# A norm between two blocks kept as scales, and the last gate by blocks, in a four-layer fp32 kernel

### Which function is being tuned?

```python
def first_block(x, ...):
    h = x
    for l in range(DEPTH):
        ...                                   # gMLP or chunk attention
        h = h + conv_ffn(rmsnorm(h, f_norm_g[l]), ...)
    return rmsnorm(h, final_norm_g)           # "fin1"

def second_block(x, p, ...):
    h = x
    for i in range(DEPTH):
        hn = rmsnorm_2(h, attn_norm[i])       # "at_norm0"
        mix = sb_rwkv_mixer(hn, ...) if i % 2 == 0 else mla_mixer(hn, ...)
        h = h + mix
        h = h + conv_glu(rmsnorm_2(h, ffn_norm[i]), ...)
        e = rmsnorm_2(p[i] @ ple_w_proj[i], ple_norm[i])
        gate = jax.nn.sigmoid(rmsnorm_2(h, ple_gate_norm[i]) @ ple_w_gate[i])
        h = h + gate * e
    return rmsnorm_2(h, final_norm)           # "fin2"
```

### What does the change do?

The seam's norm is no longer applied before the hybrid block. The product of both gains is kept in the columns of `at_norm0`; the block's early chunks run on the old residual, and the squares of the residual, plain and with the gain `fin1`, are summed beside each other. From the plain sum comes `fin_rs`, from the other with `fin_rs` the second root. `hT` itself is scaled inside the hybrid block. The last gate chunk is computed block by block (`last_gate`), its tail too; the output gain is applied ahead of the root, so that the final scaling is four products of 512 columns. Cut to its core:

```diff
 # ScalarE
-            square_norm(N_FIN1)
             for b in range(4):
                 square(N_HY, b)
+                for k in (2 * b, 2 * b + 1):
+                    last = nc.scalar.activation(slot[2 + k // 4][:, k % 4, :], hT[:, k, :], ACT.Square, scale=col("fin1", k))
+                last.then_inc(fin_sq, 1)
             split_hi(Chunk(c0).ahead())
-            root_norm(N_HY)
+            act.wait_ge(ss_summed, N_HY + 1)
+            inverse_root(fin_rs[:], half(4, 0), D, fin_made)
+            act.wait_ge(fin_mean, 1)
+            inverse_root(rs[:], rs[:], 1, rs_made)
+            split_hi(Chunk(c0 + 1).ahead())
             round_x(OUT_HY, xA)
...
+                    elif i:
+                        square(n + 1, 2, preload=False)
+                        act.wait_ge(gate_half, 1)
+                        nc.scalar.activation(pl_sg[1][:, 0, :], half(5, 0), ACT.Sigmoid).then_inc(g_on, 1)
+                        act.wait_ge(chunk_used, c.count(1))
+                        nc.scalar.activation(pl_sg[1][:, 1, :], half(1, 0), ACT.Sigmoid).then_inc(g_on, 1)
 # VectorE, end of the down projection: the folds
+                if n + 1 == N_HY:
+                    for b in (0, 4):
+                        dve.wait_ge(sq_made, 4 * N_HY + b // 2 + 2)
+                        own.mark(nc.vector.tensor_tensor(xt[:, b + 2:b + 4, :], xt[:, b + 2:b + 4, :], xt[:, b:b + 2, :],
+                                                         ALU.add))
+                    own.wait()
+                    nc.vector.tensor_tensor(xt[:, 6:8, :], xt[:, 6:8, :], xt[:, 2:4, :], ALU.add).then_inc(sq_folded, 1)
+                    dve.wait_ge(fin_sq, 4)
+                    for i in (2, 3):
+                        own.mark(nc.vector.tensor_tensor(slot[i][:, 0:2, :], slot[i][:, 0:2, :], slot[i][:, 2:4, :], ALU.add))
+                    own.wait()
+                    nc.vector.tensor_tensor(slot[2][:, 0:2, :], slot[2][:, 0:2, :], slot[3][:, 0:2, :],
+                                            ALU.add).then_inc(fin_folded, 1)
                 split_lo(Chunk(d0 + PAIRS - 1).ahead())
...
-            root(N_FIN1)
-            for k in range(KD):
-                ins = nc.vector.scalar_tensor_tensor(out=hT[:, k, :], in0=hT[:, k, :], scalar=col("fin1", k), in1=rs[:], ...)
...
+            dve.wait_ge(fin_made, 1)
+            link(nc.vector.scalar_tensor_tensor(out=rs[:], in0=half(4, 1), scalar=1.0 / D, in1=fin_rs[:], ...))
+            nc.vector.tensor_tensor(rs[:], rs[:], fin_rs[:], ALU.mult).then_inc(fin_mean, 1)
             split_lo(Chunk(c0).ahead())
             root(N_HY)
+            link(nc.vector.tensor_tensor(rs[:], rs[:], fin_rs[:], ALU.mult))
             scale_x(OUT_HY, xA, "at_norm0")
+            split_lo(Chunk(c0 + 1).ahead())
...
             split_lo(Chunk(c0 + 12).ahead())
+            for k in range(KD):
+                nc.vector.scalar_tensor_tensor(out=hT[:, k, :], in0=hT[:, k, :], scalar=col("fin1", k), in1=fin_rs[:], ...)
...
-            for k in range(KD):
-                nc.vector.scalar_tensor_tensor(out=xt[:, k, :], in0=hT[:, k, :], scalar=col("fin2", k), in1=rs[:], ...)
+            for b in range(4):
+                nc.vector.tensor_tensor(xt[:, 2 * b:2 * b + 2, :], pl_sq[:, 2 * b:2 * b + 2, :],
+                                        rs[:].unsqueeze(1).broadcast_to([P, 2, T]), ALU.mult).then_inc(xt_made, 1)
 # TensorE
             ffn(1, N_FF1, OUT_FF1, xA)
-            keep_clock(10, 3)
-            sum_quarters(N_FIN1, range(4))
...
-                    early_pair(N_HY, Chunk(c0), Chunk(c0 + 1), 5)
+                    early_pair(N_HY, Chunk(c0), Chunk(c0 + 1), 6)
...
+            def last_gate(n, c):
+                pe.wait_ge(lo_made, c.count(1))
+                pe.wait_ge(h_updated, 4 * n + 1)
+                for b, out in enumerate((half(5, 0), half(1, 0))):
+                    for k in range(KD):
+                        if b and k == 5:
+                            square_sums(n + 1, (0, 2))
+                        last = three(out, *weight(c, 2 * k + b), xA[:, k, 0, :], xA[:, k, 1, :], k == 0, k == KD - 1)
+                    last.then_inc(chunk_used if b else gate_half, 1)
...
-            keep_clock(12)
-            sum_quarters(N_FIN2, (2, 3), idle=False)
+            square_sums(N_FIN2, (3,))                # with keep_clock(8) between its two sums
```

More of the change, by code:

```diff
@@ L75 @@
 OUT_GATED, OUT_FF0, OUT_KV, OUT_Q, OUT_FF1, OUT_HY, OUT_FF2, OUT_PL0, OUT_FF3, OUT_PL1 = range(10)
-N_GM, N_FF0, N_AT, N_FF1, N_FIN1, N_HY, N_FF2, N_PL0, N_ML, N_FF3, N_PL1, N_FIN2 = range(12)
+N_GM, N_FF0, N_AT, N_FF1, N_HY, N_FF2, N_PL0, N_ML, N_FF3, N_PL1, N_FIN2 = range(11)
 EARLY = {N_GM: ("a_norm", 4), N_FF0: ("f_norm0", 2), N_AT: ("kv_norm", 3), N_FF1: ("f_norm1", 2), N_HY: ("at_norm0", 3),
@@ L83 @@
 SCALED_AT = {n: sum(c for m, (_, c) in EARLY.items() if m < n) for n in EARLY}
-FOLDED = tuple(n for n in range(12) if n not in (N_FIN1, N_FIN2))
-ADDED_BY = {n: sum(2 if m in FOLDED else 1 for m in range(n)) for n in range(12)}
+FOLDED = tuple(range(N_FIN2))
+POOLED = {n: 0 if n == N_HY else 2 if n in FOLDED else 1 for n in range(11)}
+ADDED_BY = {n: sum(POOLED[m] for m in range(n)) for n in range(11)}
 FOLD_AT = {n: i for i, n in enumerate(FOLDED)}
 FINAL_XT = 8 * 10
-FILL = (3, 9)
 GATE_BANK = (4, 6, 7, 5)
@@ L211, in build @@
                 om_mu = sb("om_mu", [P, 15], where=f)
+                fin_rs = sb("fin_rs", [P, T], where=f)
                 slot = [sb(f"slot{i}", [P, RBLK, T], where=f) for i in range(12)]
@@ L264, in build @@
         rs_made = sem("rs_made")
+        gate_half, tail_sq = sem("gate_half"), sem("tail_sq")
+        fin_sq, fin_folded, fin_made, fin_mean, fin_scaled = [
+            sem(n) for n in ("fin_sq", "fin_folded", "fin_made", "fin_mean", "fin_scaled")]
         xt_made = sem("xt_made")
@@ L438, in _ @@
             for b in range(4):
-                sp.wait_ge(xt_made, FINAL_XT + 2 * b + 2)
+                sp.wait_ge(xt_made, FINAL_XT + b + 1)
                 sp.dma_start(out[:, 2 * b:2 * b + 2], xt[:, 2 * b:2 * b + 2]).then_inc(stored, 16)
@@ L468, in _ @@
             add_squares(N_FF1)
-            add_squares(N_FIN1)
             pool.wait_ge(h_updated, 16)
@@ L473, in _ @@
             pool.dma_start(w0b, bass.AP(w0.tensor, 0, [[0, P], [1, 512]])).then_inc(hy_landed, 16)
-            add_squares(N_HY)
             pool.wait_ge(x_lo_made, 5 * (OUT_HY + 1))
@@ L477, in _ @@
             add_squares(N_FF2)
-            pool.wait_ge(h_updated, 24)
+            pool.wait_ge(h_updated, 20)
             pool.dma_start(pl_in[:], p_t[0]).then_inc(p_landed, 16)
@@ L486, in _ @@
             add_squares(N_FF3)
-            pool.wait_ge(h_updated, 36)
+            pool.wait_ge(h_updated, 32)
             pool.dma_start(pl_in[:], p_t[1]).then_inc(p_landed, 16)
@@ L835, in _ @@
             act.wait_ge(mu_ready, 1)
-            split_hi(Chunk(c0 + 1).ahead())
             hy_copy(0)
@@ L975, in ple @@
                         split_hi(c.ahead())
+                    elif i:
[4 more added lines that the diff above has]
+                        nc.scalar.activation(pl_sg[1][:, 1, :], half(1, 0), ACT.Sigmoid).then_inc(g_on, 1)
+                        nc.scalar.preload_act_table_set("natural_log_exp_and_others")
+                        break
                     act.wait_ge(chunk_used, c.count(1))
                     if g >= 2:
-                        act.wait_ge(h_updated, 4 * (n if i == 0 else n) + g - 1)
+                        act.wait_ge(h_updated, 4 * n + g - 1)
                     nc.scalar.activation(pl_sg[g % 2][:], ps[:, GATE_BANK[g], :].rearrange("p (b t) -> p b t", b=2),
@@ L1153, in scale_x @@
                 for k in range(KD):
-                    nc.vector.scalar_tensor_tensor(out=xt[:, k, :], in0=hT[:, k, :], scalar=col(gain, k), in1=rs[:],
+                    nc.vector.scalar_tensor_tensor(out=xt[:, k, :], in0=hT[:, k, :],
+                                                   scalar=col(gain, k), in1=rs[:],
                                                    op0=ALU.mult, op1=ALU.mult).then_inc(xt_made, 1)
@@ L1281, in ffn @@
                     rest_early(n + 1, 3)
-                if n + 1 in FOLDED:
+                if n + 1 in FOLDED and n + 1 != N_HY:
                     fold_squares(n + 1)
+                if n + 1 == N_HY:
[11 more added lines that the diff above has]
+                                            ALU.add).then_inc(fin_folded, 1)
                 split_lo(Chunk(d0 + PAIRS - 1).ahead())
@@ L1444, in _ @@
             scale_x(OUT_FF1, xA, "f_norm1")
+            link(nc.vector.tensor_tensor(col("at_norm0", 0, KD), col("fin1", 0, KD), col("at_norm0", 0, KD), ALU.mult))
             ffn(1, N_FF1)
-            root(N_FIN1)
-            for k in range(KD):
[L1449 to L1452, removed]
-            nc.vector.tensor_scalar(om_mu[:], col("rw_mu", 0, 15), -1.0, 1.0, ALU.mult, ALU.add).then_inc(mu_ready, 1)
[L1455 to L1460, removed]
```

(62 more changed lines are left out.)

### Where does the old version spend its time?

The page is one execution under the profiler, slowest core; times in us unless marked ns, Lnnn a source line. Parts: engine busy times, 40 slices in busy tenths (PEclk is TensorE's granted clock), DMA queues, the critical chain, the costliest instruction groups (busy, mean ns, idle before and its releaser), DMA issues.

```text
span 1321.5 us, 29315 instructions
## 1 busy us (share of the span) xinstructions
PE 1300.0 (98%) x12222; PEld 1268.0 (96%) x12222; DVE 913.0 (69%) x1297; ACT 758.1 (57%) x977; POOL 44.1 (3%) x37
## 2 busy tenths in 40 slices
PE   9999999999999999999999999999999999999997
PEld 8999999998899999999989899999999889999997
DVE  4789886488479876468746387666578779666556
ACT  6667665367657665357554166554476876554444
POOL 1010000010010000010000010000001001000000
PEclk9999999999999999999999999999999999999999
DMA  8455555545345555535401135555435335555520
GB/s 333 175 208 191 191 190 191 191 191 195 125 160 191 191 190 191 191 122 191 160 34 37 65 136 211 182 184 199 179 141 187 130 128 200 192 190 190 191 96 33
DMA packets 31981, 220.63 MB, mean 167 GB/s; under 512 B 3712, under 2 KB 3840, under 8 KB 6160
## 3 DMA queue, kind: packets, MB, share of 16 engines
q1 hardware_dynamic: 30672, 213.36, 44.7%
q0 software_dynamic: 784, 4.85, 1.1%
q10 hardware_dynamic: 432, 1.05, 0.2%
HBM read 218.20 MB, written 1.05 MB: 166 GB/s over the span
## 4 chain that ended last, share of the span: by engine, by line
PE 87%; DVE 8%; ACT 3%; issue 1%; DMA 1%; POOL 0%; SPq 0%; DVEq 0%; ACTq 0%; POOLq 0%
PE ps L1850 22%; PE ps L1851 21%; PE ps L1852 21%; PE ps L1861 17%; DVE w_lo L1102 2%; PE ps L1856 2%; PE ps L1857 2%; PE ps L1858 2%; ACT w_hi L503 1%; DVE xt L1154 1%; PE ps L2072 1%; DMA raw<-stream 1%; DVE xA L1164 1%; DVE xB L1164 0%; DVE xB L1126 0%
## 5 line engine op out<-in xcount | busy, mean ns | idle before, releaser
L1102 DVE TENSOR_TENSOR w_lo<-raw,w_hi 128x2048 fp32r<-128x2048 f32 x197 | 449.9, 2288 | 149.3 <-ACT w_hi L503 148.8
L503 ACT ACTIVATE w_hi<-raw 128x2048 fp32r<-128x2048 f32 x197 | 376.2, 1913 | 169.8 <-PE ps L1852 165.4
L1850 PE MATMUL ps<-xB,w_hi 128*128 128x256 f32 x1120 | 314.4, 281 | 1.7 <-DVE up_acc L1228 1.7
L1852 PE MATMUL ps<-xB,w_lo 128*128 128x256 f32 x1120 | 312.7, 279 | 0.0
L1851 PE MATMUL ps<-xB,w_hi 128*128 128x256 f32 x1120 | 312.6, 279 | 0.0
L1850 PEld LDWEIGHTS ps<-xB,w_hi 128*128 128x128 f32 x1120 | 210.5, 188 | 3.1 <-DVE up_acc L1228 1.9
L1850 PE MATMUL ps<-xA,w_hi 128*128 128x256 f32 x744 | 210.7, 283 | 0.5 <-DVE w_lo L1102 0.5
L1851 PEld LDWEIGHTS ps<-xB,w_hi 128*128 128x128 f32 x1120 | 210.5, 188 | 0.1
L1852 PEld LDWEIGHTS ps<-xB,w_lo 128*128 128x128 f32 x1120 | 210.5, 188 | 0.0
L1851 PE MATMUL ps<-xA,w_hi 128*128 128x256 f32 x744 | 207.7, 279 | 0.0
L1852 PE MATMUL ps<-xA,w_lo 128*128 128x256 f32 x744 | 207.6, 279 | 0.0
(11 more groups left out here) (295 smaller groups left out, 1909.3 us busy)
## 6 DMA issues: line engine op xcount, KB each, us to landing
raw<-stream SPq DMA_DIRECT2D x199, 1024.0 KB, 4.8
raw<-stream SPq DMA_DIRECT2D x4, 512.0 KB, 7.6
at_bias<-rel POOLq DMA_DIRECT2D x1, 2048.0 KB, 8.1
hT<-x_t SPq DMA_DIRECT2D x4, 256.0 KB, 7.0
lora_w<-lora POOLq DMA_DIRECT2D x1, 1024.0 KB, 5.1
out_t<-xt SPq DMA_DIRECT2D x4, 256.0 KB, 2.4
hcon<-hyc POOLq DMA_DIRECT2D x1, 576.0 KB, 4.0
wsT<-wst ACTq DMA_DIRECT2D x1, 512.0 KB, 4.4
```

Source lines behind the costliest of these rows:

```text
L503: nc.scalar.activation(w_hi[c.slot][:], raw[c.slot][:], ACT.Copy).then_inc(hi_made, 1)
L1102: nc.vector.tensor_tensor(w_lo[c.slot][:], raw[c.slot][:], w_hi[c.slot][:].bitcast(F32), ALU.subtract).then_inc(lo_made, 1)
L1850: nc.tensor.matmul(out, wh, xh, start=start, stop=False, skip_group_check=True)
L1852: return nc.tensor.matmul(out, wl, xh, start=False, stop=stop, skip_group_check=True)
```

### What were the times without the change?

| | |
|---|---|
| median of 3 runs | 1323.11 us (1323.06 to 1323.15) |
| profiled execution | 1323.27 us, span 1321.5 us |
| TensorE busy | 1300.0 us, 98% |
| VectorE busy | 913.0 us, 69% |
| ScalarE busy | 758.1 us, 57% |
| chain that ended last | PE 87%, DVE 8%, ACT 3% |

### What did the forecast say?

The prediction took the kernel as bound by TensorE, busy 98% of the span. Its terms summed as 9.4 - 1.5 + 1.7 = 9.6 us gained, so 1313.5 us, between 1310.0 and 1316.5.

### What happened to the run time?

The edit hardly moved the run time (-0.25%).

The changed kernel takes 1319.91 us (median of 8 runs, 1318.36 to 1324.46), the kernel before 1323.09 us (median of 8). The ratio is 0.9975, with a 95% interval of 0.9966 to 0.9985: by that ratio 3.3 us faster, where 9.6 us were forecast. The time lies above the forecast range. The profiled execution is the slowest of the eight, 1324.46 us: it had already lost 2.0 us before the first instruction that the change touches, and it lost 1.5 us in a later stage of unchanged code. So stages are compared here, each from its own start.

A forecast was written before the change was run, and what follows sets the result against it.

The forecast's parts named there:

- The seam: Hybrid block's start: first two chunks finished 14.3 us after the down projection in place of 23.7, a gain of 9.4 us.
- VectorE's lateness: Hybrid block's following chunks: weight halves come 5 us later relative to TensorE, which may cost 1.5 us.
- The scaling of the residual in an idle gap: Inside the hybrid block: eight operations scaling the residual fall into an idle 3.87 us of VectorE, so free.
- The end: Kernel's end: halves shrink sigmoid, products, square and scaling; two more sums and filler give some back: 1.7 us net gain.
- The way to a slower kernel that the prediction named: Hybrid projection: VectorE starves TensorE of weight halves throughout, its clock falls on every wait: 1326 us; chance of slower 0.02.

### Why was the prediction right about the seam and wrong about the gain?

The main cause of the small gain: 9.9 us saved at the seam were followed by 5.6 us of new waits and lower clock in the hybrid block's first projections, where the chain of VectorE and ScalarE had become the limit, and by 1.7 to 3.3 us of a stop of TensorE, whose instruction fetch now fell behind a weight load. The kernel became 3.3 us faster (ratio 0.9975, 0.9966 to 0.9985), where 9.6 us were forecast: the direction held, the size did not.

- **The seam (forecast 9.4 us): right.** The hybrid block projects its input in chunks of weights; the first pair, begun on the unscaled residual, is done 13.80 us after the down projection (14.3 forecast) in place of 23.66, 9.9 us saved. The reading was sound: the attention block, which already started on the unnormalised residual, showed the price of the new start. In an execution of the kernel before with some work behind this start left out, the clock did not fall and it took 22.12 us, so the saving is 8.3 to 9.9 us.
- **VectorE's lateness (forecast a loss of 1.5 us): mis-sized, it cost 5.6.** The prediction had the lateness right: the scaling of the residual was to begin some 2 us after the pair's end, and began 1.9 us after it. But it priced only the weight halves that come late. The scaled results come late too: scaling of the residual, a weight split of 2.28 us, scaling of the first chunks' results in PSUM by the root, ScalarE's copies among its own weight roundings, VectorE's token shift. The fifth chunk needs the bank that this chain frees (1.04 us of waiting), and the products of the decay need the fourth shift (2.25 us). Then TensorE's clock fell to 0.66, and the steps to the head sums took 5.22 us in place of 3.44. With 2.0 us of VectorE's split left out of the changed kernel, the time from the seam to VectorE's first product with the identity fell from 133.3 to 129.6 us, 3.7 us less, 2.0 of it by an earlier start of the decay's products and 1.7 by a clock that stayed at 1.00. With the same split left out of the kernel before, the kernel's time did not change (ratio 0.9998, 0.9988 to 1.0007): there the fourth shift was done 3.2 us before TensorE needed it, and TensorE was the limit from the third chunk on. The change had also moved this split ahead of the scaling in PSUM, where before it stood behind it; what leaving it there would have given back was not measured.
- **The scaling of the residual in an idle gap (forecast free): right, and yet the stage lost 3.3 us for a reason that the sum put at nothing.** The residual itself is scaled by eight operations of VectorE in the stage from its first product with the identity to its first copy of a state. They ran from 707.15 to 710.4 us, and the next product with the identity found VectorE idle for 0.49 us. What stopped TensorE for 2.0 us at 712 us was its own instructions: by the count of the two programs the change removed 26 products ahead of this stage, and its fetches of instructions came some 0.9 us later relative to the weight load that VectorE releases. One landed behind that load, 7.2 us after the one ahead of it, and TensorE went on 2.3 us after it had landed. With 26 small products put back the stage took 28.3 us, as before the change, with the scaling of the residual in the same place; without them 31.6, or 30.0 where the clock did not fall after the stop (in a kernel with the new seam and the old end). The Trainium skill (Runtime: NRT & Kernel Launch, section "Instruction fetch mechanics") says that instructions are fetched in blocks of 16 KiB over a DMA queue of the sequencer's own, at a cost that is mostly hidden. The trace agrees with the blocks (packets of 0.02 MB, some 4.1 us apart), and shows one whose cost was not hidden: 2.0 us.
- **The end (forecast 1.7 us): right, a little less.** The last gate chunk finished in two halves, and the output gain applied ahead of the root, were to shorten the kernel's end. 23.4 us became 22.0, 1.4 us saved, the same in three kernels with this end. What the added sums and the filler between the last two sums (1.95 us) gave back was not measured by itself.
- **The sum.** 9.9 - 5.6 - 3.3 + 1.4 = 2.4 us by these traces, inside the measured 2.0 to 4.5 us. With the old start and the stop as they were where the clock did not fall, it is 8.3 - 5.6 - 1.7 + 1.4, again 2.4. The way to a slower kernel that the prediction named, VectorE starving TensorE, did happen in part, by waits for scaled results and not for weights.

### What carries over to other kernels?

When a stage is moved earlier on the engine that bounds it, follow the other engines' chain, with what the change itself puts into it, from its new start to its next use by that engine: the wait that had slack is then the limit, and work that was free there has a price. Read a block that already has the new shape for the gain at the seam, as here, but read what follows it as well. An "issue" stop in a long unrolled stretch is worth a look at the instruction packets beside the large loads; a change in the number of instructions far ahead can move one into the other.

### What did the runs show of the hardware?

- A packet of instructions that fell behind the release of a 1 MB weight load landed 5.7 to 7.2 us after the one ahead of it, in place of some 4.1, and TensorE stopped for 2.03, 1.76 and 0.55 us in three kernels, until 2.3 to 2.4 us after the landing. That the load held the packet up is read from these times. 26 products of 64 x 64, issued some 100 us ahead, decided whether it happened.
- After such a stop of 2.03 us the granted clock went to 0.68 and 0.50 for the next 4 us; after one of 1.76 us in another kernel it stayed at 1.00. The old seam showed 0.84 from 580 to 590 us in one execution and 1.00 in another.
- Executions of unchanged code differ by some 4 us (1321.73 to 1326.08 us for the kernel before on one chip), and the changed kernel's trace lost 1.5 and 2.0 us at other places than the change. For a change of this size the stages of the trace were the better measure.
